# One PSUM bank per token window: samples in the padding, two sample slots per core

## The chip, the cores and the metric

The kernel runs on the 8 cores of one Trainium2 chip, each with its own TensorE (PE), VectorE (DVE), ScalarE (ACT), GpSimd (POOL) and SyncE (SP). The cores do not talk to each other. The time is that of the slowest core, in device microseconds.

## What is computed

One inference step of a decoder of two layers: 512 prompt tokens and 8 single-token samples with a paged cache share the weights. Layer 0 mixes tokens by stick-breaking attention, layer 1 by a causal convolution of 31 taps. Model width 1024, 16 heads of 64, feed-forward width 2816, all in fp32. Around each mixer stand two half-step feed-forward blocks and a gated per-layer embedding:

```
xp = xp + 0.5 * swiglu(rmsnorm(xp, norm_ffn1[i]), ...)      # the same for the samples xs
q, k, v = qkv_project(rmsnorm(x, norm_mix[i]), ...)         # q and k normed per head
z = q . k / sqrt(64) + bias
a[t, s] = sigmoid(z[t, s]) * prod over s < j < t of (1 - sigmoid(z[t, j])),  s < t
x = x + (a @ v) @ attn_w_o                                  # layer 1: x + conv_module(...)
x = x + 0.5 * swiglu(rmsnorm(x, norm_ffn2[i]), ...)
x = x + sigmoid(rmsnorm(x, norm_ple[i]) @ ple_w_gate[i]) * (p[i] @ ple_w_proj[i])
```

A sample attends to 512 cached positions, four pages of 128, which its page table names. Outputs are both token groups, the new keys and values, and the convolution's state.

## The kernel before, in words

Core c answers for 64 prompt tokens and sample c. What the attention needs from other tokens it computes itself: the first feed-forward block of layer 0 and its keys and values run on a window of 512 prompt tokens that ends with the core's own, with the sample as column 512 and padding up to 516. Everything after the attention runs on 96 active columns: 94 prompt tokens (64 and a halo of 30 for the convolution), the sample, one unused.

Every weight is split into two fp32r halves, `w_hi` (ScalarE, `hi`) and `w_lo` (VectorE, `lo`), and every product is three matmuls: hi by hi, lo by hi, hi by lo. `window_tile` (L514) makes one 128 x 128 weight tile times the window. As 516 fp32 columns do not fit in a bank of PSUM, an output has a slot of two banks with 258 columns in each, and each of the three products is two matmuls with the same weights. The feed-forward block has 44 gate and up tiles of 8 k each and 8 x 22 down tiles; keys and values have 16 tiles of 8 k. Three slots rotate in the feed-forward block, two in the attention; `slot_free` waits until VectorE has evacuated the older one.

In the attention every engine walks the same list, the table `STEPS`: `half` t is half a key or value tile on TensorE, and behind each half stand the pieces that follow it. VectorE evacuates a tile at each odd half, and takes its pieces strictly in order. The pieces that matter here:

- `sums`: squares of a key tile summed per head on TensorE (`head_sums`, L626), copied by VectorE, turned into a factor on ScalarE; `keys` applies it.
- `scores`, `turned`, `out`: one head of the prompt: scores (L666), two sigmoids on ScalarE, a scan (L1397) and a product (L1403) on VectorE, the transpose (L677), the product with the values (L687).
- `value_t`: a value tile transposed by TensorE and copied by ScalarE.
- `spread`: TensorE copies the sample's query to all partitions (`query_spread`, L641) and VectorE scales it into `q_bc` (L1390).
- `page`: GpSimd has gathered a page of cached keys (L1744) and multiplied it by `q_bc` (L1752); VectorE sums per head into `zs` (`page_scores`, L1412). The two buffers of `page` alternate: the gather of page g+1 is issued after the product of page g and after the reduction of page g-1.
- `softplus`, `later`: the sample's log weights and their sums over later positions; ScalarE then makes the weights `aw` (L1046).
- Four pages of V are gathered into four buffers; GpSimd multiplies each by `aw` (L1766) and adds them up (L1769). `sample` sums over partitions on TensorE (L704), `sampled` puts the result beside the heads.

Of the kernel before, what the change touches and what calls it, by code (L numbers as in the profile page):

```python
# [38 lines left out]
A = QN + 2  # L39
T = SEQ + 4  # L40
HALF = T // 2
# [31 lines left out]
NVEC = COL_QROW + HD  # L73
NCONST = 5 * P


# [26 lines left out]
def raw_places():  # L103
# [35 lines left out]
    14: (("lo", 0), ("keys", 2), ("keys", 3), ("out", 1), ("scores", 3), ("turned", 2), ("page", 2),),  # L139
    15: (("value_t", 2),),  # L140
    16: (("out", 2), ("turned", 3), ("scores", 4),),
    17: (("hi", 0), ("page", 3),),
    18: (("lo", 0), ("out", 3), ("turned", 4), ("scores", 5),),
    19: (("sums", 4), ("sums", 5), ("softplus", 0),),
    20: (("keys", 4), ("keys", 5), ("value_t", 3), ("scores", 6),),
    21: (("turned", 5), ("out", 4), ("hi", 0), ("turned", 6), ("scores", 7), ("scores", 8),),
    22: (("lo", 0), ("out", 5), ("turned", 7),),
    23: (("later", 0), ("out", 6), ("turned", 8), ("scores", 9), ("sums", 6), ("out", 7), ("sums", 7),),
# [5 lines left out]
    29: (("scores", 15), ("hi", 0), ("out", 11), ("turned", 13), ("sample", 0),),  # L154
    30: (("lo", 0), ("sampled", 0), ("value_t", 6), ("turned", 14),),
    32: (("out", 12), ("out", 13), ("turned", 15), ("value_t", 7), ("out", 14), ("out", 15), ("hi", 0), ("lo", 0),),
# [79 lines left out]
def build_program():  # L236
# [6 lines left out]
    xt = dram("xt", [P, KD, T])  # L243
# [11 lines left out]
    out_k = dram("out_k", [P, KD, OWN + 2], kind="ExternalOutput")  # L255
    out_v = dram("out_v", [OWN, D], kind="ExternalOutput")
    out_vs = dram("out_vs", [P, KD], kind="ExternalOutput")
    out_g = dram("out_g", [P, KD, HALO], kind="ExternalOutput")
    out_s = dram("out_s", [P, KD, HALO], kind="ExternalOutput")

    ctx = ExitStack()
    with ctx:
# [20 lines left out]
        v_s = sb("v_s", [P, KD])  # L283
        page_t = sb("page_t", [P, PG], I32)
        row_t = sb("row_t", [P, PG], I32)
        index = sb("index", [P, PG], I32)
# [6 lines left out]
        ident, ones, head_ones, from_here, sel = (con[:, n * P:(n + 1) * P] for n in range(5))  # L293
# [8 lines left out]
        ROW = T * 4  # L302
        R_H, R_A, R_T = KD * ROW, 3 * KD * ROW, 3 * KD * ROW + 2 * max(PARTS) * ROW

        x, h_hi, h_lo, a_hi, a_lo, r_bc, sq, gr, prod, acc, ur = stage_memory(
            0, ("x", [P, KD, T], F32), ("h_hi", [P, KD, T], F32R), ("h_lo", [P, KD, T], F32R),
            ("a_hi", [P, max(PARTS), T], F32R), ("a_lo", [P, max(PARTS), T], F32R), ("r_bc", [P, T], F32),
            ("sq", [P, 2, T], F32), ("gr", [P, 2, T], F32), ("prod", [P, 2, T], F32), ("acc", [P, T], F32), ("ur", [P, T], F32))

        before, = stage_memory(R_T + 5 * ROW, ("before", [P, P], F32))  # L310

        k_t, = stage_memory(0, ("k_t", [P, KD, T], F32))
        v_tok, q_tok, sg_m, sg_p, zs, ls, sps, runs, aw = stage_memory(
            R_A, ("v_tok", [P, PG, D], F32), ("q_tok", [A, D], F32), ("sg_m", [P, 2, SEQ], F32), ("sg_p", [P, 3, SEQ], F32),
            ("zs", [P, PG, NH], F32), ("ls", [P, PG, NH], F32), ("sps", [P, PG, NH], F32), ("runs", [P, PG, NH], F32),
            ("aw", [P, PG, NH], F32))
# [13 lines left out]
        taps_s, = stage_memory(R_P, ("taps_s", [P, KD, TAPS], F32))  # L330
        (b_hi, b_lo, sg, pm, y_raw, y_b, y_n, c_f, c_hi, c_lo, s_conv, p_t, p_hi, p_lo, taps) = stage_memory(
# [3 lines left out]
            ("c_lo", [P, KD, A], F32R), ("s_conv", [P, KD, TAPS], F32),  # L335
# [48 lines left out]
        def halves(row):  # L384
            return row.rearrange("p (b n) -> p b n", b=2)
# [1531 lines left out]
```

## Time and profile before

| what | value |
|---|---|
| median of 3 runs | 995.48 us (994.59 to 996.32) |
| the profiled execution | 994.66 us |
| its span, on the slowest core | 993.1 us (the cores: 985.9 to 993.1) |
| mean granted TensorE clock | 0.986 |
| busy: PE, DVE, ACT, POOL | 939.0, 641.3, 480.9, 100.3 us |
| weights streamed by SP | 179 MB in 52.8% of 16 DMA engines' time |

The profile is one execution, taken on the slowest core. Times are microseconds from the span's start. Matmuls are pipelined, so that a row's duration is longer than the distance from one start to the next; a pace is read from starts. The first feed-forward block ends at about 404 us, queries are projected until 418 us, and keys, values and attention fill the time to 584 us.

### The profile page before, as it was taken

How to read it: one execution, taken by the hardware profiler on the slowest of the kernel's cores; microseconds unless marked ns; L12 is line 12 of the kernel's file. 1: busy time of each engine (PE TensorE's matmuls, PEld its weight loads, DVE VectorE, ACT ScalarE, POOL GpSimd, SP SyncE). 2: the span in 40 equal slices, each digit the busy share in tenths (PEclk: the TensorE clock that was granted, in tenths of full speed). 3: DMA queues.
4: the chain of work that ended last, by engine and by line, in shares of the span. 5: the costliest groups of instructions: out<-in, count | busy, mean ns of one | idle time of the engine just before them, and what ended most of it. 6: DMA issues, size and time to landing. Idle time of an engine off the chain costs nothing.

```text
span 993.1 us, 15606 instructions; the slowest of 8 cores (985.9 to 993.1 us)
## 1 busy us (share of the span) xinstructions
PE 939.0 (95%) x6022; PEld 786.8 (79%) x6022; DVE 641.3 (65%) x526; ACT 480.9 (48%) x490; POOL 100.3 (10%) x64
## 2 busy tenths in 40 slices
PE   3999999999999999999999889999899989699997
PEld 3999999999999999798877676777567655466774
DVE  6644423444323446756655558989988887888996
ACT  3422211322212233543656247777787675567775
POOL 5000000000000004404205201000000006000000
PEclk9999999999999999999989799999999999799999
DMA  8422222222322222541231179999999999299993
GB/s 264 181 85 90 110 99 86 86 85 86 121 92 86 86 86 86 175 165 69 74 124 44 51 236 327 344 346 329 342 345 328 344 344 347 41 315 340 346 337 117
DMA packets 28967, 187.67 MB, mean 189 GB/s; under 512 B 4592, under 2 KB 4912, under 8 KB 7264
## 3 DMA queue, kind: packets, MB, share of 16 engines
q1 hardware_dynamic: 24992, 178.99, 52.8%
q0 software_dynamic: 1408, 4.89, 1.7%
q10 hardware_dynamic: 2496, 2.81, 1.0%
q8 instruction: 49, 0.80, 0.3%
q14 instruction: 22, 0.18, 0.1%
HBM read 185.50 MB, written 1.18 MB: 188 GB/s over the span
## 4 chain that ended last, share of the span: by engine, by line
PE 74%; DVE 11%; DMA 5%; issue 5%; ACT 4%; ACTq 0%; DVEq 0%; SPq 0%
PE ps L514 45%; PE ps L588 22%; DVE w_lo L1282 5%; DMA w_raw<-weights 4%; PE ps L666 2%; PE ps L599 2%; ACT w_hi L909 2%; DMA x<-xt 1%; DVE sg_m L1397 1%; PE ps L687 1%; DVE y_raw L1639 1%; PE ps L626 1%; PE ps L677 1%; PE ps L780 0%; DVE stats L1293 0%
## 5 line engine op out<-in xcount | busy, mean ns | idle before, releaser
L1282 DVE TENSOR_TENSOR w_lo<-w_raw,w_hi 128x2048 fp32r<-128x2048 f32 x107 | 244.3, 2292 | 58.4 <-ACT w_hi L909 57.7
L909 ACT ACTIVATE w_hi<-w_raw 128x2048 fp32r<-128x2048 f32 x107 | 204.0, 1910 | 105.9 <-PE ps L514 74.2
L514 PE MATMUL ps<-h_hi,w_hi 128*128 128x258 f32 x960 | 199.3, 289 | 17.4 <-DVE h_lo L1288 15.5
L514 PE MATMUL ps<-h_lo,w_hi 128*128 128x258 f32 x960 | 195.8, 286 | 0.0
L514 PE MATMUL ps<-h_hi,w_lo 128*128 128x258 f32 x960 | 195.1, 285 | 0.0
L514 PEld LDWEIGHTS ps<-h_hi,w_hi 128*128 128x128 f32 x960 | 151.0, 192 | 21.1 <-issue 20.7
L514 PEld LDWEIGHTS ps<-h_lo,w_hi 128*128 128x128 f32 x960 | 151.7, 192 | 0.0
L514 PEld LDWEIGHTS ps<-h_hi,w_lo 128*128 128x128 f32 x960 | 150.8, 192 | 0.0
L1282 DVE TENSOR_TENSOR w_lo<-w_more,w_hi 128x2048 fp32r<-128x2048 f32 x57 | 129.7, 2288 | 16.8 <-ACT w_hi L909 16.1
L588 PE MATMUL ps<-w_hi,n_hi 128*96 128x512 f32 x312 | 124.6, 399 | 9.7 <-DVE n_lo L1514 5.6
L588 PE MATMUL ps<-w_hi,n_lo 128*96 128x512 f32 x312 | 123.0, 394 | 0.0
L909 ACT ACTIVATE w_hi<-w_more 128x2048 fp32r<-128x2048 f32 x57 | 108.9, 1913 | 27.9 <-PE ps L588 21.1
L588 PE MATMUL ps<-w_lo,n_hi 128*96 128x512 f32 x312 | 122.1, 391 | 0.0
L588 PEld LDWEIGHTS ps<-w_hi,n_hi 128*96 128x96 f32 x312 | 50.2, 161 | 35.3 <-issue 16.0
L1336 DVE TENSOR_TENSOR ur<-ps,r_bc 128x516 f32<-128x516 f32 x22 | 15.3, 695 | 91.9 <-PE ps L514 91.9
L514 PE MATMUL ps<-a_lo,w_hi 128*128 128x258 f32 x352 | 71.1, 283 | 0.0
L514 PE MATMUL ps<-a_hi,w_hi 128*128 128x258 f32 x352 | 71.1, 283 | 0.0
L514 PE MATMUL ps<-a_hi,w_lo 128*128 128x258 f32 x352 | 71.0, 283 | 0.0
L969 ACT ACTIVATE a_hi<-prod 128x516 fp32r<-128x516 f32 x22 | 14.0, 636 | 113.0 <-DVE prod L1341 113.0
L588 PEld LDWEIGHTS ps<-w_lo,n_hi 128*96 128x96 f32 x312 | 50.7, 162 | 22.0
L588 PEld LDWEIGHTS ps<-w_hi,n_lo 128*96 128x96 f32 x312 | 50.2, 161 | 19.0
L514 PEld LDWEIGHTS ps<-a_lo,w_hi 128*128 128x128 f32 x352 | 54.8, 190 | 0.0
(210 smaller groups left out, 1147.2 us busy)
## 6 DMA issues: line engine op xcount, KB each, us to landing
w_raw<-weights SPq DMA_DIRECT2D x109, 1024.0 KB, 11.7
w_more<-weights SPq DMA_DIRECT2D x60, 1024.0 KB, 15.9
x<-xt ACTq DMA_DIRECT2D x4, 516.0 KB, 10.5
w_raw<-weights SPq DMA_DIRECT2D x2, 512.0 KB, 7.4
out_y<-x_tok SPq DMA_DIRECT2D x2, 192.0 KB, 2.3
con<-consts SPq DMA_DIRECT2D x1, 320.0 KB, 8.5
out_k<-k_t ACTq DMA_DIRECT2D x1, 264.0 KB, 5.8
out_v<-v_tok ACTq DMA_DIRECT2D x1, 192.0 KB, 3.9
```

The source lines that it names most:

```text
L514: ins = pe.matmul(ps[:, s + b, 0:HALF], wt[:, pair_slot(u), w], mv[:, k, b * HALF:(b + 1) * HALF], start=first and n == 0, stop=last and n ...
L588: ins = pe.matmul(out, st[:, k, :], wt[:, pair_slot(u), w0:w0 + width], start=first and n == 0, stop=last and n == 2)
L599: ins = pe.matmul(ps[0:A, bank, 0:width], full[:, k, :], raw(u)[:, w0:w0 + width], start=first, stop=last)
L626: ins = pe.matmul(ps[:, banks_of(o) + b, 0:HALF], head_ones, prod[:, m % 2, b * HALF:(b + 1) * HALF], start=True, stop=True)
L666: pe.matmul(ps[0:QN, 4 + h % 2, :], q_t[r, hp, 0:QN], k_t[r, hp, 0:SEQ], start=True, stop=False)
L677: ins = pe.transpose(ps[:, 6, c * QN:(c + 1) * QN], sg_p[0:QN, h % 3, c * P:(c + 1) * P], ident[0:QN, 0:QN])
L687: ins = pe.matmul(ps[r, 7, 0:QN], v_tok[:, c, h * HD:(h + 1) * HD], a_t[:, h % 2, c, :], start=c == 0, stop=c == PG - 1)
L909: act.activation(w_hi[:, n % SPLIT, :], raw(u), ACT.Copy).then_inc(split_hi, 1)
L969: act.activation(a_hi[:, f, :], prod[:, q % 2, :], ACT.Copy).then_inc(a_hi_ok, 1)
L1282: dve.tensor_tensor(w_lo[:, n % SPLIT, :], raw(SPLITS[n]), w_hi[:, n % SPLIT, :].bitcast(F32), ALU.subtract).then_inc(split_lo, 1)
L1336: dve.tensor_tensor(halves(ur[:, :]), slot(o + 1), halves(r_bc[:, :]), ALU.mult).then_inc(evac, 1)
L1397: dve.tensor_tensor_scan(row, row, zero_row, 1.0, ALU.mult, ALU.max).then_inc(scan_ok, 1)
```

## The change

The window is 512 columns and fits in one bank. The sample moves into the window itself: for cores 0 to 6 the first columns are padding ahead of the prompt, and samples sit in columns 0 and 1 of it. Core 7 has no padding, so there are two sample slots per core (`NS`): core 0 carries samples 0 and 7, cores 1 to 6 their own twice, core 7 a spare copy whose results are dropped (its columns are prompt tokens). A factor `kept` zeroes the values of the sample columns for the prompt's heads. The active columns are 94 tokens and the two samples, so 96 as before; before the attention small copies bring the two columns of `h_hi`, `h_lo` and `x` to the end of the window.

```diff
-                    for b in range(2):
-                        ins = pe.matmul(ps[:, s + b, 0:HALF], wt[:, pair_slot(u), w], mv[:, k, b * HALF:(b + 1) * HALF],
-                                        start=first and n == 0, stop=last and n == 2)
+                    ins = pe.matmul(slot(o), wt[:, pair_slot(u), w], mv[:, k, 0:SEQ], start=first and n == 0, stop=last and n == 2)
...
-                if 2 < o < OUT_XT:
-                    pe.wait_ge(evac, o - 2)
+                if WINDOW_BANKS <= o < OUT_XT:
+                    pe.wait_ge(evac, o - WINDOW_BANKS + 1)
...
-                for b in range(2):
-                    ins = pe.matmul(ps[:, 6 + b, :], sel[0:A, :], q_tok[:, b * NB:(b + 1) * NB], start=True, stop=True)
-                ins.then_inc(qb_mm, 1)
+                for s, bank in enumerate(SPREAD_BANKS):
+                    for b in range(2):
+                        ins = pe.matmul(ps[:, bank + b, :], sel[s][0:A, :], q_tok[:, b * NB:(b + 1) * NB], start=True, stop=True)
+                    ins.then_inc(qb_mm, 1)
...
+            dve.wait_ge(evac, OUT_XT)
+            dve.tensor_copy(x[:, :, SEQ:T], x[:, :, 0:NS]).then_inc(x_copied, 1)
...
-            def query_spread():
-                dve.wait_ge(qb_mm, 1)
+            def query_spread(s):
+                dve.wait_ge(qb_mm, s + 1)
+                if s:
+                    dve.wait_ge(kq_ok, PG * s)
...
-            pool.wait_ge(qb_ok, 1)
-            for g in range(PG):
+            for g in range(NS * PG):
+                if g % PG == 0:
+                    pool.wait_ge(qb_ok, g // PG + 1)
...
-    9: (("hi", 0),),
-    10: (("value_t", 1), ("page", 1), ("scores", 1), ("lo", 0), ("scores", 2), ("turned", 0),),
-    12: (("out", 0),),
+    9: (("hi", 0), ("page", 1),),
+    10: (("value_t", 1), ("scores", 1), ("lo", 0), ("scores", 2), ("turned", 0), ("page", 2),),
+    12: (("out", 0), ("page", 3), ("spread", 1),),
```

In the rest of the table pages 4 to 7 stand at steps 14, 15, 16 and 18 (pages 2 and 3 stood at 14 and 17). `later` moves from step 23 to step 20, with a new piece `weights` that makes `aw` there with two table loads of its own (before, it was made behind the last sums at step 23). `sample` moves from step 29 to 31 and `sampled` from 30 to 32. The value copy on ScalarE becomes two instructions, and everything of the samples (scores, weights, convolution state, outputs) has two slots.

VectorE around steps 9 to 13, before (`zs<-page` is a page's reduction, `gr` and `sq` the evacuation of a key and a value tile, `sg_m` and `sg_p` a head's scan and product):

```order
L1412 TENSOR_REDUCE zs<-page 128x16
L1397 SCALAR_TENSOR_TENSOR sg_m<-sg_m,zero 94x512
L1403 TENSOR_TENSOR sg_p<-sg_p,sg_m 94x511
L1282 TENSOR_TENSOR w_lo<-w_raw,w_hi 128x2048
L1397 SCALAR_TENSOR_TENSOR sg_m<-sg_m,zero 94x512
L1403 TENSOR_TENSOR sg_p<-sg_p,sg_m 94x511
L1456 TENSOR_TENSOR gr<-ps,r_bc 128x516
L1456 TENSOR_TENSOR sq<-ps,r_bc 128x516
L1465 COPY prod<-ps 128x516 x2
```

The same stretch of VectorE now:

```order
L1438 TENSOR_REDUCE zs<-page 128x16
L1423 SCALAR_TENSOR_TENSOR sg_m<-sg_m,zero 94x512
L1429 TENSOR_TENSOR sg_p<-sg_p,sg_m 94x511
L1300 TENSOR_TENSOR w_lo<-w_raw,w_hi 128x2048
L1423 SCALAR_TENSOR_TENSOR sg_m<-sg_m,zero 94x512
L1429 TENSOR_TENSOR sg_p<-sg_p,sg_m 94x511
L1438 TENSOR_REDUCE zs<-page 128x16
L1481 TENSOR_TENSOR gr<-ps,r_bc 128x512
L1438 TENSOR_REDUCE zs<-page 128x16
L1416 SCALAR_TENSOR_TENSOR q_bc<-ps,vec 128x1024
L1481 TENSOR_TENSOR sq<-ps,r_bc 128x512
L1490 COPY prod<-ps 128x512 x2
```

Two page reductions and the second query spread now stand ahead of the value tile's evacuation and the copies of the head sums.

GpSimd from the first page of V on, before (`page`, `page_2`, `page_3` are the buffers):

```order
L1744 DMA page<-cache_v,index 128x1024 x2
L1744 DMA page_2<-cache_v,index 128x1024
L1744 DMA page_3<-cache_v,index 128x1024
L1766 TENSOR_TENSOR page<-page,aw 128x1024 x2
L1769 TENSOR_TENSOR page<-page 128x1024
L1766 TENSOR_TENSOR page_2<-page_2,aw 128x1024
L1769 TENSOR_TENSOR page<-page,page_2 128x1024
L1766 TENSOR_TENSOR page_3<-page_3,aw 128x1024
L1769 TENSOR_TENSOR page<-page,page_3 128x1024
```

The first sample's share of it now:

```order
L1796 TENSOR_TENSOR page<-page,aw 128x1024 x2
L1800 TENSOR_TENSOR page<-page 128x1024
L1769 DMA page<-cache_v,index 128x1024
L1796 TENSOR_TENSOR page_2<-page_2,aw 128x1024
L1800 TENSOR_TENSOR page<-page,page_2 128x1024
L1769 DMA page_2<-cache_v,index 128x1024
L1796 TENSOR_TENSOR page_3<-page_3,aw 128x1024
L1800 TENSOR_TENSOR page<-page,page_3 128x1024
L1769 DMA page_3<-cache_v,index 128x1024
```

Between the sums, gathers for the second sample's pages are issued into the buffers that have come free; its four products, three sums and one more gather follow.

## Rows read from the trace of the kernel before

**Rows 1.** The page: busy shares, and the chain that ended last by line.
```profile
PE 939.0 (95%) x6022; PEld 786.8 (79%) x6022; DVE 641.3 (65%) x526; ACT 480.9 (48%) x490; POOL 100.3 (10%) x64
...
PE ps L514 45%; PE ps L588 22%; DVE w_lo L1282 5%; DMA w_raw<-weights 4%; PE ps L666 2%; PE ps L599 2%; ACT w_hi L909 2%; DMA x<-xt 1%; DVE sg_m L1397 1%; PE ps L687 1%; DVE y_raw L1639 1%; PE ps L626 1%; PE ps L677 1%; PE ps L780 0%; DVE stats L1293 0%
```

**Rows 2.** Stages: length, busy (instructions) of PE PEld DVE ACT POOL, clock, DMA, GB/s.
```profile
60.00:390.00 330.00, 330.00 (x2737) 330.00 (x2736) 134.62 (x129) 79.14 (x71) 7.28 (x7) 1.00 0.27 93
...
418.00:500.00 82.00, 80.99 (x602) 71.69 (x601) 53.47 (x51) 37.33 (x54) 20.83 (x10) 1.00 0.35 120
500.00:536.00 36.00, 33.77 (x222) 27.38 (x221) 17.28 (x26) 22.14 (x35) 3.32 (x2) 0.91 0.22 83
536.00:556.00 20.00, 15.96 (x116) 12.82 (x115) 17.66 (x10) 6.01 (x12) 16.23 (x6) 0.99 0.22 66
556.00:584.00 28.00, 25.79 (x172) 20.13 (x170) 9.99 (x13) 10.43 (x22) 0.00 (x0) 0.82 0.27 87
584.00:993.00 409.00, 382.31 (x1682) 259.90 (x1682) 352.90 (x247) 287.61 (x260) 21.06 (x10) 0.99 0.91 306
```

**Rows 3.** The same view, window matmuls (L514) alone, 100 to 390 us.
```profile
100.00:390.00 290.00, 290.00 (x2406) 290.00 (x2405) 1.00 0.27 94
```

**Rows 4.** Timeline of PE (start, duration, what): active projections of 512 columns.
```profile
699.97 0.39 PE L588 MATMUL ps<-w_hi,n_hi 128*96 128x512 f32 x1
...
702.98 0.40 PE L588 MATMUL ps<-w_hi,n_lo 128*96 128x512 f32 x1
```

**Rows 5.** Timeline of PE: query spread, third and fourth head sums, sample product.
```profile
444.19 1.88 PE L641 MATMUL ps<-q_tok,con 96*128 96x512 f32 x4
...
469.55 2.05 PE L626 MATMUL ps<-prod,con 128*128 128x258 f32 x8
...
569.71 1.87 PE L704 MATMUL ps<-con,page 128*128 128x1 f32 x16
```

**Rows 6.** Timeline of POOL: pages 2 and 3 of K, first and last of V.
```profile
456.87 0.97 POOL L1744 DMA_INDIRECT page<-cache_k,index  x1 [4.52 <-DVE zs L1412]
460.95 2.99 POOL L1752 TENSOR_TENSOR page<-page,q_bc 128x1024 f32<-128x1024 f32 x1 [3.11 <-DMA page<-cache_k,index]
464.09 3.45 POOL L1744 DMA_INDIRECT page<-cache_k,index  x1 [0.15 <-issue]
473.88 2.94 POOL L1752 TENSOR_TENSOR page<-page,q_bc 128x1024 f32<-128x1024 f32 x1 [6.33 <-DMA page<-cache_k,index]
...
532.68 4.13 POOL L1766 TENSOR_TENSOR page<-page,aw 128x1024 f32<-128x1024 f32 x2 [33.84 <-ACT aw L1046]
...
547.82 4.84 POOL L1769 TENSOR_TENSOR page<-page 128x1024 f32<-128x1024 f32 x1
```

**Rows 7.** Timeline of DVE, 446 to 551 us, single instructions.
```profile
446.19 1.22 DVE L1390 SCALAR_TENSOR_TENSOR q_bc<-ps,vec 128x1024 f32<-128x1024 f32 x1 [0.37 <-PE ps L641]
...
460.53 1.22 DVE L1397 TENSOR_TENSOR_SCAN sg_m<-sg_m,zero 94x512 f32<-94x512 f32 x1 [2.71 <-ACT sg_m L1019]
...
468.00 0.69 DVE L1403 TENSOR_TENSOR sg_p<-sg_p,sg_m 94x511 f32<-94x511 f32 x1 [0.17 <-DVE sg_m L1397]
...
469.54 0.70 DVE L1456 TENSOR_TENSOR sq<-ps,r_bc 128x516 f32<-128x516 f32 x1 [0.25 <-PE ps L514]
...
480.59 1.21 DVE L1412 TENSOR_REDUCE zs<-page 128x16 f32<-128x1024 f32 x1
...
497.95 0.70 DVE L1456 TENSOR_TENSOR sq<-ps,r_bc 128x516 f32<-128x516 f32 x1 [0.20 <-PE ps L514]
...
550.35 3.39 DVE L1397 TENSOR_TENSOR_SCAN sg_m<-sg_m,zero 94x512 f32<-94x512 f32 x1
```

**Rows 8.** Stages as in rows 2: a wait of PE and the time behind it.
```profile
551.00:556.00 5.00, 1.34 (x11) 1.16 (x10) 4.20 (x4) 0.00 (x0) 1.66 (x1) 0.98 0.62 210
556.00:566.00 10.00, 10.00 (x35) 6.27 (x34) 1.64 (x2) 3.47 (x7) 0.00 (x0) 0.50 0.10 21
```

**Rows 9.** Timeline of ACT: a table load.
```profile
527.91 1.28 ACT L1067 ACT_TABLE_LOAD   x1
```

More of the change, by code:

```diff
@@ L543, in stat @@
                 for part in sums:
-                    for b in range(2):
-                        ins = pe.matmul(ps[:, 6 + b, 0:HALF], ones, part[:, b * HALF:(b + 1) * HALF],
-                                        start=part is acc, stop=part is sums[-1])
+                    ins = pe.matmul(ps[:, 6, :], ones, part[:, :], start=part is acc, stop=part is sums[-1])
                 ins.then_inc(stat_mm, 1)
@@ L624, in head_sums @@
                 pe.wait_ge(k_sq, m + 1)
-                for b in range(2):
-                    ins = pe.matmul(ps[:, banks_of(o) + b, 0:HALF], head_ones, prod[:, m % 2, b * HALF:(b + 1) * HALF],
-                                    start=True, stop=True)
-                finish(ins, o)
+                finish(pe.matmul(slot(o), head_ones, prod[:, m % 2, :], start=True, stop=True), o)
             def queries_turned():
@@ L701, in sample_values @@
                 slot_free(o)
[L702 to L704 removed]
+                pe.wait_ge(pv_ok, NS * (2 * PG - 1))
+                for s in range(NS):
+                    for m in range(KD):
+                        ins = pe.matmul(ps[:, banks_of(o), s * KD + m:s * KD + m + 1], value_sums[s][:, m * P:(m + 1) * P], ones[:, 0:1],
+                                        start=True, stop=True)
                 finish(ins, o)
@@ L719, in _ @@
                     queries_turned()
-                elif what == "spread":
+                elif what == "spread" and n == 0:
                     query_spread()
@@ L1888, with before, samples_of, window @@
-    x_of = window(a["x_prompt"][0], a["x_sample"][:, 0], SEQ, T)
-    p_of = [window(a["p_prompt"][n, 0], a["p_sample"][n, :, 0], QN, A) for n in range(2)]
+    def before(prompt, c, n):
+        end = (c + 1) * OWN
+        have = prompt[max(0, end - n):end]
+        return np.concatenate([np.zeros((n - have.shape[0], prompt.shape[1]), np.float32), have])
+    def samples_of(c):
+        return [c, CORES - 1] if c == 0 else [min(c, CORES - 2)] * NS
+    def window(c):
+        x = before(a["x_prompt"][0], c, SEQ)
+        if c < CORES - 1:
+            x[0:NS] = a["x_sample"][samples_of(c), 0]
+        return x
@@ L1890, with embeddings, vecs_of @@
+    def embeddings(c, n):
+        return np.concatenate([before(a["p_prompt"][n, 0], c, QN), a["p_sample"][n, samples_of(c), 0]])
+    def vecs_of(c):
+        kept = np.ones((P, 1), np.float32)
+        if c < CORES - 1:
+            kept[0:NS] = 0.0
+        return np.concatenate([vecs, kept], axis=1)
     maps = []
     for c in range(CORES):
+        state = np.stack([features(a["state_conv"][0, n]) for n in samples_of(c)], axis=2)
         maps.append({
-            "weights": units, "vecs": vecs, "consts": consts, "mask": mask, "taps_all": taps, "rows": rows,
+            "weights": units, "vecs": vecs_of(c), "consts": consts, "mask": mask, "taps_all": taps, "rows": rows,
```

313 lines of the change are left out of this document (166 added, 147 removed).

## The prediction

> **What bounds the kernel now.** I read the busy shares first, then the chain that ended last, then the stages, then single engines in the attention stage. TensorE is busy 939.0 of 993.1 us and its window matmuls (L514) alone are 45% of the chain [rows 1]. The stages differ [rows 2]. From 60 to 390 us (first feed-forward block on all 516 columns) TensorE is busy without a gap and VectorE 134.62 of 330 us, so only TensorE's pace counts. From 418 to 500 us (keys, values and first heads) TensorE is still busy 80.99 of 82 us: there is no slack, and whatever holds it is paid in full. From 536 to 584 us it is not: it is busy 15.96 of 20 us in a stretch in which GpSimd runs 16.23 us, and then runs 28 us at a mean granted clock of 0.82. After 584 us weights stream at 306 GB/s with 0.91 of the DMA engines' time, and the change leaves that part nearly alone. So the change has to be priced in two stages: up to 418 us it touches the bound, in 418 to 584 us it adds work beside a TensorE that cannot wait.
>
> **The matmuls.** A window tile and k cost six matmuls of 258 columns, three of 512 afterwards. 2406 of the old ones fill 290 us, 120.5 ns each [rows 3], so a pair costs 241.1 ns. The nearest row for the new one is the active projection, 512 columns against 96 stationary ones: 13 starts from 699.97 to 702.98 us, 231.5 ns each [rows 4]. That saves 9.6 ns per pair. The bounds: if what the old instruction costs beyond its columns (120.5 less 258/2.4 = 107.5, 13.0 ns) is per instruction, the new one costs 213.3 + 13.0 = 226.3 ns and saves 14.8; if time goes by columns, it costs 239.2 and saves 1.9. I take 9.6, from the row with the same columns. The feed-forward block has 22 x 16 + 176 = 528 tile-k's times 3, 1584 pairs; the first 24 wait for VectorE anyway. 1560 x 9.6 = **-15.0 us** (-3.0 to -23.1). Keys and values have 384 pairs, 3.7 us, of which about a third falls into waits found below: **-2.5 us** (0 to -5.7).
>
> The Trainium skill (TensorE: Matmul & The Clock Gate, Part 1, "Wait — 56ns, not 53.3ns?") has a start-to-start time of N/2.4 plus about 2.5 ns. By it a pair costs 220 ns, the new matmul 215.8, and the block would save 4.2 x 1560 = 6.6 us. The rows above disagree with it at both sizes, and they decide.
>
> **A second spread.** The step `spread` now sends both samples' queries through TensorE at once. The one spread is a row of 1.88 us [rows 5] on a TensorE without slack: **+1.7 us**, since part of the row overlaps what follows.
>
> **The cache pages of K.** This is the term that decides. GpSimd handles pages one after the other: it starts the gather of page g+1 only when page g is multiplied and the page before is reduced on VectorE, since there are two buffers. Before, four pages had their reductions at steps 8, 10, 14 and 17 of the schedule; now eight stand at 8, 9, 10, 12, 14, 15, 16 and 18, and VectorE waits in order at each.
> A quick cycle is page 2's: gather at 456.87, product from 460.95, ended at 463.94, so 7.1 us. A slow one is page 3's: gather at 464.09 (3.45 us instead of 0.97), product from 473.88 to 476.82, 12.7 us [rows 6]; VectorE worked beside it until 468.69, in page 2's it was mostly idle [rows 7].
> Up to there the changed order asks the same of GpSimd, so page 3's product ends at about 476.8 on this time axis. VectorE ends the head of step 10 at 468.69, then has the added reduction of page 2 (1.21) and a key tile's evacuation (0.70): it stands at page 3 at 470.6 and waits 6.2 us. Then the reduction (1.21) and the second query spread (1.22) come before the value tile's evacuation, which was at 469.54 and is now at 479.3 [rows 7]. Queued behind VectorE's wait are that evacuation, both copies of the head sums and the next weight split; TensorE's second head sum needs the bank, and its sums at 469.55 started without any wait [rows 5]. So nearly all of 9.7 us is lost.
> Four cycles follow: page 7's product ends between 476.8 + 4 x 7.1 = 505.2 and 476.8 + 4 x 12.7 = 527.6. VectorE would come to it at 497.95 [rows 7] + 9.7 = 507.7. While VectorE waits it does not disturb GpSimd, so two cycles are quick; the other two begin beside its work and end beside its wait, and I give each half of the surcharge: 510.8, which is 3.1 us of waiting, and 1.2 for the reduction. An idle TensorE then gets the low clock: after the gap at 551 to 556 us it ran ten us at 0.50 [rows 8]. I count 1 of the 5 us that this can cost, as VectorE is late by then anyway. Together 9.7 + 4.3 + 1 = **+15 us** (4 by the first rival, to 36 with four slow cycles and the clock in full).
>
> The Trainium skill (SBUF — State Buffer, "SBUF: two separate sides") says that GpSimd and VectorE share a port pair as an exclusive lock, taken by VectorE instructions with two SBUF inputs or in a two-port mode. By it page 3's gather would be free once the product at 468.00 ends, at 468.7, and with the 3.1 us that page 2's gather needed after its issue the product would start at 471.8; the row has 473.88, so evacuations out of PSUM seem to hold it too. By the rule page 3 would be 2 us earlier and the K term 13 us.
>
> **The weights and the V pages.** The weights of the sample are made at step 20 instead of 23, with two table loads of ScalarE of their own, 1.28 us each [rows 9], ahead of a head's sigmoids: **+2 us** (0 to 3). GpSimd then has eight products, six sums and four more gathers instead of four products and three sums, which took from 532.68 to 552.66 us [rows 6]. While they run, VectorE's scan of 1.22 us takes up to 3.39 [rows 7], and TensorE lost 4.0 us in 536 to 556 plus half a clock after it. The second twenty us lie earlier, beside key and value tiles, where VectorE is busy 17.28 of 36 us [rows 2]: **+3 us** (0 to 9). Sums of V are wanted by step 31 instead of 29; the new block is some twice the old 20 us plus four gathers, about 45 us, and already step 29 (569.71) came 72 us after step 19 (497.95), so nobody waits for it [rows 5, 7].
>
> **The rest.** The sample's output product doubles, 1.87 us [rows 5]: **+1.9 us**. The copies of the two sample columns before the attention, the doubled convolution of the samples and smaller instructions: **+0.9 us** (0 to 2). The split of each value copy on ScalarE in two lies beside an engine that is busy 37.33 of 82 us [rows 2], and counts nothing; were that cover gone, eight more instructions of the kind are under 6 us, at the 0.70 us of an evacuation.
>
> **The sum**: -15.0 - 2.5 + 1.7 + 15 + 2 + 3 + 1.9 + 0.9 = +7.0 us on the profiled execution's 994.66 us (span 993.1 and 1.6 around it): 1001.7; the median of the runs is 0.8 higher, so **1002.4 us**.
>
> **Rivals.** *The pages are in time.* If every gather runs at the quick pace because VectorE is mostly idle there, page 3 ends at 471.2, the value tile is 4.1 us late, and page 7 ends at 499.6, ahead of VectorE at 502: no further wait. Then -15.0 - 3.7 + 1.7 + 4 + 2 + 1 + 1.9 + 0.9 = -7.2, **988 us**. For it: GpSimd's gathers at 0.97 us whenever VectorE is idle. Against it: page 3's own row, which ends before anything in the order has changed for it. It holds if that product ends before about 473.
> *Half and half.* Two of the waits shrink: 993.5 to 997.5 us.
> *The wider matmul is no cheaper.* By columns the gain is 3.0 us, the K term stays: **1014 us**. Against it stands the row of 231.5 ns.
> *The fixed part vanishes.* If one weight load per 512 columns hides entirely, 213.3 ns, a pair saves 27.8 and the block 43 us: **970 us** with all waits. No row comes near it.
>
> **How the numbers follow.** The forecast 0.50, pages in time 0.28, half and half 0.13, no cheaper 0.06, fixed part vanishing 0.03. A change within 0.2% (2 us) is about what a measurement of this kernel can tell from none. Faster holds the second and the last case, 0.31; same 0.13; slower the forecast and the fourth, 0.56. The forecast's own range is 998 to 1012; the range of eight in ten takes in most of the pages in time: 985 to 1012.
>
> **What would show it.** The window matmul's starts 231 ns apart (right), 226 or 239 (the bounds). The second block of keys beginning about 16 us earlier than 418 us. VectorE idle before its fourth page reduction for about 6 us, released by GpSimd, and TensorE idle before the third and fourth head sums; the end of page 7's product about 93 us after the keys begin. If VectorE never waits for a page product, the K term is wrong; if the wait is there and TensorE does not stop, its cover is larger than I read.

## The result, and the profile after

| | before | changed |
|---|---|---|
| median of 4 runs | 995.9 us | 1012.12 us (1010.53 to 1012.51) |
| ratio, 95% interval | | 1.0142 (1.0087 to 1.0198) |
| the profiled execution, its span | 994.66, 993.1 us | 1012.17, 1010.3 us |
| mean granted TensorE clock | 0.986 | 0.963 |

The change makes the kernel slower by 1.4% by the ratio, and by 16.2 us by the medians. The forecast was 1002.4 us with a range of 985 to 1012: the sign is right, the time lies at the range's upper end, 0.1 us outside, and 9.7 us above the forecast. (Of one experiment below, two of the four runs were disturbed on one die and are left out, so it has no interval.) The page's busy shares and chain, which answer to [rows 1]:

```profile
PE 935.6 (93%) x4052; PEld 683.7 (68%) x4052; DVE 656.7 (65%) x533; ACT 486.0 (48%) x502; POOL 133.8 (13%) x83
...
PE ps L524 43%; PE ps L597 21%; DVE w_lo L1300 5%; DMA w_raw<-weights 4%; ACT w_hi L920 2%; PE ps L608 2%; PE ps L675 1%; DMA page<-cache_k,index 1%; DMA x<-xt 1%; PE ps L696 1%; DVE y_raw L1664 1%; PE ps L636 1%; DVE sg_m L1423 1%; PE ps L686 1%; POOL page L1778 0%
```

A third of TensorE's instructions are gone, GpSimd works 134 us instead of 100, and two lines stand among the chain's largest that did not: the gather of K pages and GpSimd's product (L1778). By stages, as [rows 2] (columns as there; the first row is the feed-forward block, keys and values begin at 400.2, the attention ends at 597):

```profile
60.00:375.00 315.00, 315.00 (x1368) 256.60 (x1367) 134.13 (x131) 78.80 (x72) 8.60 (x7) 1.00 0.27 97
400.20:500.00 99.80, 83.85 (x351) 57.99 (x349) 60.63 (x55) 38.10 (x58) 32.02 (x17) 0.92 0.35 118
500.00:536.00 36.00, 24.41 (x93) 16.14 (x93) 22.22 (x17) 14.88 (x24) 25.59 (x15) 0.78 0.27 94
536.00:556.00 20.00, 17.50 (x58) 9.90 (x59) 11.48 (x12) 10.90 (x14) 14.15 (x6) 0.75 0.24 79
556.00:598.00 42.00, 39.91 (x225) 30.57 (x224) 18.29 (x22) 16.20 (x37) 0.00 (x0) 0.87 0.66 127
598.00:1010.00 412.00, 385.78 (x1682) 261.34 (x1681) 353.15 (x247) 287.80 (x260) 21.62 (x10) 0.97 0.91 300
```

TensorE was busy 80.99 of 82 us in the first attention stage; now it is busy 83.85 of 99.8. The gain sits in front of that. Window matmuls alone (L524), as [rows 3]:

```profile
100.00:375.00 275.00, 275.00 (x1196) 224.27 (x1195) 1.00 0.27 96
```

That is 229.9 ns for one matmul of 512 columns, against 241.1 for a pair before. The loss is four waits of TensorE. Its timeline (a row ends with the idle time ahead of it and what ended that; L636 are head sums, L686 a transpose, L696 an output):

```profile
461.69 2.05 PE L636 MATMUL ps<-prod,con 128*128 128x512 f32 x2 [8.30 <-DVE sq L1481]
...
497.36 2.04 PE L636 MATMUL ps<-prod,con 128*128 128x512 f32 x2 [6.36 <-DVE sq L1481]
...
518.13 0.70 PE L686 MATMUL ps<-con,sg_p 94*128 94x94 f32 x3 [6.58 <-ACT a_t L1045]
...
537.56 0.70 PE L696 MATMUL ps<-a_t,v_tok 128*64 128x94 f32 x3 [6.22 <-DVE o_lo L1433]
```

The first is the one that was predicted; at the second a wait was predicted too, with another cause. VectorE's timeline, with the rows that answer to [rows 7] (L1438 a page's reduction, L1416 the second query spread, L1481 a tile's evacuation, L1300 a weight split, L1423 and L1429 a head's scan and product):

```profile
451.37 0.68 DVE L1481 TENSOR_TENSOR gr<-ps,r_bc 128x512 f32<-128x512 f32 x1
458.49 1.22 DVE L1438 TENSOR_REDUCE zs<-page 128x16 f32<-128x1024 f32 x1 [6.45 <-POOL page L1778]
459.62 1.22 DVE L1416 SCALAR_TENSOR_TENSOR q_bc<-ps,vec 128x1024 f32<-128x1024 f32 x1
460.75 0.68 DVE L1481 TENSOR_TENSOR sq<-ps,r_bc 128x512 f32<-128x512 f32 x1
...
488.61 4.15 DVE L1300 TENSOR_TENSOR w_lo<-w_raw,w_hi 128x2048 fp32r<-128x2048 f32 x1 [2.69 <-ACT w_hi L920]
...
494.83 1.21 DVE L1438 TENSOR_REDUCE zs<-page 128x16 f32<-128x1024 f32 x1
496.15 0.29 DVE L1443 TENSOR_TENSOR zs<-zs,vec 128x128 f32<-128x128 f32 x1
496.39 0.69 DVE L1481 TENSOR_TENSOR sq<-ps,r_bc 128x512 f32<-128x512 f32 x1
...
510.61 2.94 DVE L1423 TENSOR_TENSOR_SCAN sg_m<-sg_m,zero 94x512 f32<-94x512 f32 x1 [3.83 <-ACT sg_m L1034]
513.73 2.51 DVE L1429 TENSOR_TENSOR sg_p<-sg_p,sg_m 94x511 f32<-94x511 f32 x1 [0.17 <-DVE sg_m L1423]
...
530.10 4.95 DVE L1429 TENSOR_TENSOR sg_p<-sg_p,sg_m 94x511 f32<-94x511 f32 x1 [0.17 <-DVE sg_m L1423]
```

VectorE stands 6.45 us at the fourth page (steps 12 and 13), then reduces it and makes the second spread, and only then evacuates the value tile on which TensorE's head sum waits. At 488.61 a weight split takes 4.15 us instead of 2.28, beside GpSimd's product of page 7, and a page's reduction still stands between it and the value tile's evacuation: the second wait. At 510.61 and 530.10 scans and products of heads take two to seven times their usual 1.22 and 0.69 us, beside GpSimd's work on V: the third and fourth wait. GpSimd's timeline, as [rows 6], around pages 3 to 7 of K and at the start of V:

```profile
445.72 3.45 POOL L1769 DMA_INDIRECT page<-cache_k,index  x1
456.05 2.34 POOL L1778 TENSOR_TENSOR page<-page,q_bc 128x1024 f32<-128x1024 f32 x1 [6.87 <-DMA page<-cache_k,index]
458.53 0.97 POOL L1769 DMA_INDIRECT page<-cache_k,index  x1
462.53 2.37 POOL L1778 TENSOR_TENSOR page<-page,q_bc 128x1024 f32<-128x1024 f32 x1 [3.03 <-DMA page<-cache_k,index]
...
488.21 2.40 POOL L1778 TENSOR_TENSOR page<-page,q_bc 128x1024 f32<-128x1024 f32 x1 [3.17 <-DMA page<-cache_k,index]
...
508.71 3.76 POOL L1796 TENSOR_TENSOR page<-page,aw 128x1024 f32<-128x1024 f32 x2 [7.19 <-ACT aw L1061]
512.62 3.07 POOL L1800 TENSOR_TENSOR page<-page 128x1024 f32<-128x1024 f32 x1
```

With each of the four waits the granted clock fell to 0.50 (1.2 of 2.4 GHz) for 10.2 us, as in these stretches (columns as in [rows 2]):

```profile
457.20:467.40 10.20, 5.71 (x12) 3.84 (x13) 7.11 (x7) 3.99 (x5) 6.87 (x4) 0.50 0.15 51
494.80:505.00 10.20, 6.69 (x13) 4.24 (x14) 5.49 (x13) 4.82 (x8) 3.78 (x4) 0.50 0.71 252
```

So there were two theories when the experiments began. **A**: the second slot's work on GpSimd holds VectorE (by order at the K pages, by slowing it at the V pages), VectorE holds TensorE, and the low clock behind each wait adds to it. **Rivals**: the waits come from the weights at step 20 or the new slots; the low clock is the cost, or costs nothing; the work itself is too much for VectorE.

### The profile page after: what moved, and what is told of

Same layout as the page of the kernel before. It is cut to its first block, busy times and chain, and to the rows that moved or that the text cites. A ratio compares the mean times of both kernels' runs of the same rounds, so it can differ in the third digit from the quotient of the medians.

```text
span 1010.3 us, 11738 instructions; the slowest of 8 cores (1000.5 to 1010.3 us)
## 1 busy us (share of the span) xinstructions
PE 935.6 (93%) x4052; PEld 683.7 (68%) x4052; DVE 656.7 (65%) x533; ACT 486.0 (48%) x502; POOL 133.8 (13%) x83
## 4 chain that ended last, share of the span: by engine, by line
PE 72%; DVE 11%; DMA 7%; issue 5%; ACT 4%; POOL 0%; ACTq 0%; DVEq 0%; POOLq 0%; SPq 0%
PE ps L524 43%; PE ps L597 21%; DVE w_lo L1300 5%; DMA w_raw<-weights 4%; ACT w_hi L920 2%; PE ps L608 2%; PE ps L675 1%; DMA page<-cache_k,index 1%; DMA x<-xt 1%; PE ps L696 1%; DVE y_raw L1664 1%; PE ps L636 1%; DVE sg_m L1423 1%; PE ps L686 1%; POOL page L1778 0%
## 5 line engine op out<-in xcount | busy, mean ns | idle before, releaser
L1300 DVE TENSOR_TENSOR w_lo<-w_raw,w_hi 128x2048 fp32r<-128x2048 f32 x107 | 246.5, 2312 | 60.9 <-ACT w_hi L920 60.0
L524 PE MATMUL ps<-h_hi,w_hi 128*128 128x512 f32 x480 | 195.7, 408 | 16.3 <-DVE h_lo L1306 13.5
L524 PE MATMUL ps<-h_lo,w_hi 128*128 128x512 f32 x480 | 192.3, 401 | 0.0
L524 PE MATMUL ps<-h_hi,w_lo 128*128 128x512 f32 x480 | 191.9, 400 | 0.0
L1300 DVE TENSOR_TENSOR w_lo<-w_more,w_hi 128x2048 fp32r<-128x2048 f32 x57 | 129.6, 2288 | 15.9 <-ACT w_hi L920 15.2
L524 PEld LDWEIGHTS ps<-h_hi,w_hi 128*128 128x128 f32 x480 | 92.0, 192 | 45.2 <-issue 24.3
L524 PEld LDWEIGHTS ps<-h_lo,w_hi 128*128 128x128 f32 x480 | 92.2, 192 | 21.8 <-issue 1.0
L524 PEld LDWEIGHTS ps<-h_hi,w_lo 128*128 128x128 f32 x480 | 92.0, 192 | 21.2
L597 PEld LDWEIGHTS ps<-w_hi,n_hi 128*96 128x96 f32 x312 | 50.3, 161 | 35.8 <-issue 16.2
L524 PE MATMUL ps<-a_hi,w_hi 128*128 128x512 f32 x176 | 68.6, 390 | 0.0
L524 PE MATMUL ps<-a_lo,w_hi 128*128 128x512 f32 x176 | 68.5, 389 | 0.0
L524 PE MATMUL ps<-a_hi,w_lo 128*128 128x512 f32 x176 | 68.5, 389 | 0.0
L597 PE MATMUL ps<-w_hi,b_hi 128*96 128x512 f32 x132 | 52.7, 399 | 0.5 <-DVE w_lo L1300 0.4
## 6 DMA issues: line engine op xcount, KB each, us to landing
w_raw<-weights SPq DMA_DIRECT2D x109, 1024.0 KB, 11.2
```

The lines of the kernel that those rows point to most:

```text
L524: ins = pe.matmul(slot(o), wt[:, pair_slot(u), w], mv[:, k, 0:SEQ], start=first and n == 0, stop=last and n == 2)
L597: ins = pe.matmul(out, st[:, k, :], wt[:, pair_slot(u), w0:w0 + width], start=first and n == 0, stop=last and n == 2)
L1300: dve.tensor_tensor(w_lo[:, n % SPLIT, :], raw(SPLITS[n]), w_hi[:, n % SPLIT, :].bitcast(F32), ALU.subtract).then_inc(split_lo, 1)
```

## The experiments

Each kernel is told by its ratio to the kernel before on the same chip, since the chips differ, and by two times out of its trace, medians over the eight cores: **F** from the first window matmul to the first key matmul, **A** from there to the end of the last head's output. What follows to the span's end, **R**, is 410.0 us before and 411.6 in the changed kernel.

| kernel | ratio (95%) | F | A |
|---|---|---|---|
| before | 1 | 405.4 | 164.8 |
| changed | 1.0142 (1.0087 to 1.0198) | 388.7 | 194.1 |
| one slot's pages | see text | 388.7 | 167.1 |
| one slot's V | 1.0042 (0.9992 to 1.0092) | 388.7 | 185.2 |
| one slot's K | 0.9971 (0.9914 to 1.0028) | 388.7 | 175.3 |
| matmul in halves | 1.0297 (1.0268 to 1.0326) | 402.1 | 196.0 |
| waits filled | 1.0161 (1.0119 to 1.0203) | 388.8 | 192.9 |
| V on TensorE | 1.0210 (1.0174 to 1.0247) | 388.8 | 199.3 |
| V on TensorE, K later | 1.0117 (1.0080 to 1.0155) | 388.7 | 190.9 |
| V on VectorE | 1.0151 (1.0026 to 1.0275) | 388.7 | 197.9 |
| V on VectorE, K late | 0.9972 (0.9921 to 1.0024) | 388.7 | 177.7 |
| the same, K products of slot 1 on VectorE | 0.9968 (0.9925 to 1.0010) | 388.8 | 177.5 |
| the same, six places for V | 0.9891 (0.9822 to 0.9959) | 388.7 | 171.0 |
| the same, all products on VectorE | 0.9959 (0.9913 to 1.0005) | 388.7 | 173.2 |

### Which pages cost what: one slot, one slot's V, one slot's K

```diff
-            for g in range(NS * PG):
+            for g in range(PG):
...
-            for s in range(NS):
+            for s in range(1):
                 total = value_pages[VALUE_PLACES[s][0]]
```

The first hunk (with before's places for the four reductions) leaves out slot 1's K pages, the second its V pages.

> The second slot's pages are left out: GpSimd gathers, multiplies and adds only the four pages of K and four of V of slot 0, the second query spread is dropped, and VectorE's page reductions stand at steps 8, 10, 14 and 17 again as before the change; slot 1 takes slot 0's scores and sums. Everything else of the change stays (one-bank matmuls, weights at step 20, two columns of outputs). Theory A (GpSimd's second slot holds VectorE, VectorE holds TensorE, and each wait draws the low clock): the waits of 8.3, 6.4 and 6.2 us ahead of TensorE's instructions at 461.69, 497.36 and 537.56 us go, and their 10.2 us at half clock with them; about 30 us less than the changed kernel, 980 to 984 us, faster than the kernel before by 12 to 16 us. Theory B (the weights at step 20 with their table loads, or the one-bank order of matmuls and slots, cause the waits): within 8 us of the changed kernel, 1004 to 1012 us, and waits of over 5 us stay in front of the head sums.

> Of the second slot only the V pages are left out (four V gathers, four products, three sums of GpSimd; slot 1 takes slot 0's sum). All eight pages of K stay in their places. Theory A: the waits of 8.3 us at 461.69 and 6.4 us at 497.36 stay, that of 6.2 us at 537.56 with the low clock behind it goes: 9 to 12 us less than the changed kernel, 1000 to 1003 us. Rival V (contention of the V pages is the main cost): over 18 us less, under 994 us.

> Of the second slot only the K pages and the second query spread are left out: four page reductions at steps 8, 10, 14 and 17, slot 1 takes slot 0's scores. All eight pages of V stay. Theory A: TensorE's waits at the head sums (8.3 and 6.4 us) go with their low clock (2.8 and 3.8 us), those at the transpose of 518.13 and the output of 537.56 us stay: some 19 to 22 us less than the changed kernel, 990 to 993 us. Rival V: under 8 us less, above 1004 us.

All three came out as theory A expected. Without the second slot's pages the kernel took 981.45 and 982.2 us, some 30 us less than the changed kernel and 14 less than the one before; without its V pages 1000.3 us, without its K pages 992.44. In A the K pages cost 194.1 - 175.3 = 18.8 us, the V pages 194.1 - 185.2 = 8.9, both 27.0: the two add up nearly. TensorE's waits at the head sums stay exactly where K stays (timeline of the run without slot 1's V) and go where it goes; the wait at an output stays where V stays (timeline of the run without slot 1's K):

```profile
462.55 1.19 PE L636 MATMUL ps<-prod,con 128*128 128x512 f32 x1 [7.30 <-DVE sq L1481]
```

```profile
519.18 1.17 PE L696 MATMUL ps<-a_t,v_tok 128*64 128x94 f32 x6 [5.07 <-DVE o_lo L1433]
```

The third wait (518.13 us in the changed kernel) is there even with one slot, since the weights at step 20 start slot 0's V right beside head 6's scan (run with one slot, timelines of PE and VectorE):

```profile
500.11 0.86 PE L686 MATMUL ps<-con,sg_p 94*128 94x94 f32 x4 [6.38 <-ACT a_t L1045]
```

```profile
492.58 2.95 DVE L1423 TENSOR_TENSOR_SCAN sg_m<-sg_m,zero 94x512 f32<-94x512 f32 x1 [3.31 <-ACT sg_m L1034]
```

Theory A stands for the second slot; the rival with the weights and slots as the cause falls, except for that one wait. Its cost was not measured by itself: A with one slot exceeds A before by 2.3 us, and the savings at the matmuls are in that too.

### The matmul by itself

```diff
-                    ins = pe.matmul(slot(o), wt[:, pair_slot(u), w], mv[:, k, 0:SEQ], ...)
+                    for b in range(2):
+                        c = slice(b * SEQ // 2, (b + 1) * SEQ // 2)
+                        ins = pe.matmul(slot(o)[:, c], wt[:, pair_slot(u), w], mv[:, k, c],
+                                        start=first and n == 0 and b == 0, stop=last and n == 2 and b == 1)
```

> The changed kernel with every window matmul in two of 256 columns side by side in the same bank, the same weights for both, as before the change in number of instructions; all else as changed. The matmul term by itself. Theory A: what the wider matmul saves (a pair of 258 columns took 241 ns, one of 512 columns takes about 231) is the price of the second instruction, so a pair costs 239 to 241 ns again, the first feed-forward block takes 1584 x 8 to 10 = 12 to 16 us longer and keys and values 1 to 3 us: 1024 to 1030 us. Rival C (time goes by columns, the saving comes from 4 fewer columns or from the slots in one bank): within 4 us of the changed kernel, and matmuls 116 ns apart.

This came out as theory A expected: F grows by 13.4 us, 8.5 ns for each of 1584 pairs, and A by 1.9. Its window matmuls alone, on core 5:

```profile
100.00:375.00 275.00, 275.00 (x2302) 275.00 (x2302) 1.00 0.27 93
```

119.5 ns each, 238.9 a pair, where the single one takes 229.9. So 9 of the 11.2 ns saved against the kernel before are the second instruction's, and 2.2 came with the four columns fewer and the slots in one bank, which this run does not part; the rival that time goes by columns falls.

### The low clock

```diff
+            def filled(rounds, bank=2):
+                for _ in range(rounds):
+                    pe.matmul(ps[:, bank, :], h_hi[:, 0, 0:P], h_hi[:, 1, 0:SEQ], start=True, stop=True)
```

> The changed kernel with matmuls that nobody reads ahead of TensorE's four long waits: 32 of 512 columns before the head sums of key tile 3, 24 before those of tile 5, 25 before the transpose of head 6, 24 before the output of head 6; 0.23 us each, so 5.6 to 7.4 us of work in waits of 6.2 to 8.3 us. Theory A (each wait lets the granted clock fall, and the half clock behind it costs 2.8 + 3.8 + 3.7 + 4.2 = 14.5 us on top of the waits): the waits end when they ended before, the stretches at 0.50 behind them are gone, and the kernel takes 10 to 15 us less than the changed one, 997 to 1002 us. Rival D (the clock falls for another reason, or TensorE's time behind the waits is hidden, since VectorE is late there anyway): the time stays within 4 us of the changed kernel or rises.

The expectation missed, and rival D came true: A falls by 1.2 us only, and the ratio does not fall. Of the four stretches that were at 0.50, the first and the third are at full clock, the second and the fourth at 0.69 and 0.68 (the first two, windows of that run):

```profile
457.00:467.00 10.00, 8.60 (x39) 6.20 (x38) 6.67 (x6) 3.59 (x5) 6.20 (x4) 1.00 0.18 54
495.00:505.00 10.00, 5.69 (x12) 3.19 (x11) 5.17 (x13) 4.45 (x8) 3.79 (x4) 0.69 0.74 223
```

Yet the next wait ends no earlier: the head sum that started at 497.36 us starts at 498.70 here, and keys begin at 400.6 us on that core, 0.4 later than on the other. TensorE reaches it sooner and waits longer. So this half of theory A fell as far as the run goes, with two stretches lifted and two shortened: in this stage VectorE sets the time, and a slower TensorE fits into its lag. R is 413.9 us in this run, 2.3 more than in the changed kernel; why is open.

### Taking V away from GpSimd

First to TensorE, which takes a page of V as weights and the slot's `aw` as two moving columns:

```diff
+                for m in range(KD):
+                    for n in range(PG):
+                        ins = pe.matmul(ps[:, banks_of(o), 2 * m:2 * m + 2], value_pages[n][:, m * P:(m + 1) * P],
+                                        aw[:, s, n, 2 * m:2 * m + 2], start=n == 0, stop=n == PG - 1)
```

> GpSimd's products and sums of V are replaced: TensorE multiplies each gathered page of V (as weights, 128 columns at a time) with the weights of its two heads and adds the four pages up in PSUM, 32 matmuls of two columns per slot (slot 0 at step 27, slot 1 at step 31, with the four gathers of slot 1 between them). The K pages stay in the changed kernel's places. Theory A: GpSimd no longer works beside VectorE's scans behind step 20, so the wait at 537.56 us (6.2 us and 4.2 us of half clock) goes and the one at 518.13 us shrinks by 3 to 4 us, against 4 to 5 us more of TensorE for twice the small matmuls; the waits at the head sums stay: 1000 to 1004 us. Rival W (the wait at 518.13 us and what follows come from the weights at step 20 alone, contention costs nothing): 1010 us or more.

> As the kernel with V on TensorE, and the K pages later in the order, none of them ahead of a value tile's evacuation: pages 3 to 7 at the ends of steps 14, 15, 16, 18 and 20, the second query spread behind page 3, the log weights at step 23 behind the last head sums, later sums and weights at step 25. Theory A: the waits at the head sums go as well; 20 us less than V on TensorE alone, 978 to 985 us, faster than the kernel before by 11 to 17 us. Rival M (the waits only move to the new places, as GpSimd's eight cycles set the pace): above 995 us, with VectorE waiting for page products over 5 us in steps 14 to 20.

Both missed. In the first, the wait at 537.56 us went and that at 518.13 shrank to 3.0, with a scan of 1.22 us again: over half of that wait is GpSimd's V beside the scan, and the rest stays with V off GpSimd. But 32 such matmuls are 64 rows, as an fp32 product takes two, and last 11.9 us (timeline of PE, then two windows):

```profile
553.84 11.86 PE L717 MATMUL ps<-aw,page 128*128 128x2 f32 x64
```

```profile
553.80:555.90 2.10, 2.10 (x22) 2.10 (x21) 0.26 (x1) 0.56 (x2) 0.00 (x0) 0.99 2.24 66
555.90:565.50 9.60, 9.60 (x47) 9.60 (x47) 0.00 (x0) 0.00 (x0) 0.00 (x0) 0.50 0.33 83
```

The second slot's take 10.3 us, so with two slots that is some 22 us, where the changed kernel's sample product takes 4.75. I had counted rows as matmuls and charged 4 to 5 us. Placing K later took 8.4 us off A here (199.3 to 190.9), not 20; a wait of 4.9 us at the head sums of tile 5 stayed, behind a weight split of 4.24 us.

Then to VectorE, in places where it waited for others:

```diff
+                dve.tensor_tensor(by_head, by_head, aw[:, s, g, :].unsqueeze(2).broadcast_to([P, NH, HD]), ALU.mult).then_inc(pv_ok, 1)
+                if g:
+                    dve.wait_ge(pv_ok, (2 * PG - 1) * s + 2 * g)
+                    dve.tensor_tensor(total, total, value_pages[n], ALU.add).then_inc(pv_ok, 1)
...
-    31: (("sample", 0),),
+    31: (("weighed", 7),),
```

> The products and sums of both slots' V pages move from GpSimd to VectorE (eight products, six sums, some 1.2 us each by the query spread's row of 1,024 columns, 17 us in all), spread over steps 24 to 31, where VectorE waited for others more than half of the time; sample at step 32. K pages and weights stay as in the changed kernel. Theory P (what V costs is GpSimd working beside VectorE and stretching its scans and products, not the amount of work): the wait at 537.56 us goes, the scans take 1.2 us throughout, the two waits at the head sums stay: 8 to 13 us less than the changed kernel, 999 to 1004 us. Rival Q (VectorE is the bound of the whole attention, so 17 us more of it is paid): 1015 to 1030 us.

> As V on VectorE, and slot 1's K pages where VectorE has time: slot 0's four at steps 8, 10, 14 and 17 as before the change, the second query spread behind them, slot 1's at steps 19, 21, 22 and 23, log weights behind the last head sums of step 23, later sums and weights at step 25, V on VectorE from step 26. Theory A with P: the waits at the head sums of steps 13 and 19 go too: 18 to 26 us less than the changed kernel, 986 to 994 us, faster than the kernel before by 2 to 10 us. Rival Q: 1000 us or more, as the work is paid wherever it stands.

> As the one with slot 1's K pages late and V on VectorE, and slot 1's four K products on VectorE as well (about 1.2 us each), so that GpSimd only gathers from step 18 on. Theory P (GpSimd beside VectorE costs more than the work itself): 2 to 5 us less than with these products on GpSimd, 983 to 990 us. Rival Q: 2 to 5 us more.

V on VectorE alone missed (A 197.9, 3.8 us more than in the changed kernel). The mechanism of theory P is there, with scans of 1.22 us throughout and no wait at 537.56 us, but a new wait of 13.5 us at the sample's product took the gain. With slot 1's K late as well, and the weights at step 25, the waits at the head sums shrink to 1.9 us or less and A falls by 20.2 us to 177.7, the largest step of all. Even so the ratio of 0.9972 is not to be told from 1, and the medians on that chip, 1000.06 us against 998.89 before, show no gain where 2 to 10 us were expected. Taking the products of slot 1's K too changed A by 0.2 us: no difference, where theory P had 2 to 5 us less and rival Q as much more. In all three one wait stands at the end. On the slowest core of the last of the three, timelines of GpSimd, VectorE and PE:

```profile
555.03 2.24 POOL L1790 DMA_INDIRECT page<-cache_v,index  x1 [10.97 <-DVE page L1482]
```

```profile
568.67 1.23 DVE L1479 TENSOR_TENSOR page<-page,aw 128x1024 f32<-128x1024 f32 x1 [9.15 <-DMA page<-cache_v,index]
```

```profile
571.37 6.96 PE L714 MATMUL ps<-con,page 128*128 128x1 f32 x32 [13.64 <-DVE page L1482]
```

With four places, the last page of V can be gathered only when a page of its own slot is summed, and the sample's product stands 13.64 us for it (13.5 in the run with V on VectorE alone). The next kernel takes that away.

### Two more places for V

The key tiles' buffers are free from step 24 on:

```diff
-        VALUE_PLACES = ((0, 1, 2, 3), (1, 2, 3, 2))
+        VALUE_PLACES = ((0, 1, 2, 3), (4, 5, 1, 2))
-        value_pages = (page[:, 0, :], page[:, 1, :], page_2[:, :], page_3[:, :])
+        value_pages = (..., *(t[:, :, :].rearrange("p b s -> p (b s)") for t in (gr, prod)))
```

> As the one with slot 1's K products and all V on VectorE, with two more places for pages of V: the key tiles' buffers gr and prod (4 KB each), which are free from step 24 on, take slot 1's first two pages, so that the last page is gathered behind slot 0's third and not behind slot 1's second; V on VectorE in steps 26 to 30, sample at step 31 again. In the run without the two places TensorE stood idle 13.4 us ahead of the sample's output product on core 5, VectorE 9.0 us for the last page, whose gather was issued at 553.45 us and landed at about 566, and the product behind it took 6.6 us at the low clock in place of 4.4. Theory A with P: that wait goes and the low clock with it, 13 to 18 us less than without the two places: 978 to 985 us, 1.0 to 1.8% faster than the kernel before. Rival Q (the order only moves the wait): above 992 us.

> As the one with six places, and slot 0's four K products on VectorE as well: GpSimd multiplies nothing in the attention and only gathers. Theory P (a GpSimd product beside VectorE costs more than the same product on VectorE): 0 to 4 us less than with six places alone. Rival Q (in steps 8 to 17 VectorE has no time left): 2 to 6 us more, with TensorE waiting at the head sums of step 13.

The six places bring 987.86 us (986.77 to 993.38) where the kernel before has a median of 995.33 on that chip, ratio 0.9891 (0.9822 to 0.9959): faster than both kernels, though 3 us outside what was expected. The wait ahead of the sample's product is 3.4 us on the slowest core. A fell by 6.5 us, half of the 13 that were the least expected: I had gone by the slowest core's wait, and the median over the cores is 10.3 us without the two places and 3.3 with them. The slowest core, whose A is 178.8, stood 8.16 us for ScalarE, which was held for 11.82 us in the issue of one output transfer (its timeline; 0.52 us in the run with four places):

```profile
535.18 11.82 ACTq L1069 DMA_DIRECT2D out_v<-v_tok  x1
```

What held it is open. All products on VectorE came out no better: A is 2.2 us longer, where theory P had 0 to 4 us less, and the intervals of the ratios overlap.

## Why the prediction was right in sign and 10 us short

The parts, by the table:

| term | forecast | measured | from |
|---|---|---|---|
| feed-forward block (F) | -15.0 | -16.7 | 405.4 to 388.7 |
| keys' and values' matmuls, weights, sample product, small parts | +2.3 | +2.3 | one slot's pages: 164.8 to 167.1 |
| K pages and second spread | +16.7 | +18.8 | leaving them out |
| V pages of slot 1 | +3 | +8.9 | leaving them out |
| behind the attention (R) | in the small parts | +1.6 | 410.0 to 411.6 |
| sum | +7.0 | +16.2 | medians of the runs |

Left out together, K and V cost 27.0 and not 27.7; with that the measured terms make +14.2. The table's terms are medians over cores while the slowest core sets the time. On that core, number 5 in both profiles, the first window matmul began 1.5 us earlier, F fell by 16.6, A rose by 31.8 and R by 3.5: together the 17.2 us between the two spans. The second row's agreement is partly luck: of its parts only the sum was measured, and the kernel with one slot's pages has the wait of 6.38 us behind step 20, which the forecast has only as the weights' 2 us.

*The matmuls* were right: 229.9 ns against 231.5 forecast, from the row of the same columns [rows 4]. The Trainium skill (TensorE: Matmul & The Clock Gate, Part 1, "Wait — 56ns, not 53.3ns?") has N/2.4 plus about 2.5 ns, 215.8 for this one and 109.2 for 256 columns; the traces show 229.9 and 119.5, and they decide. The two rivals about the matmul are out.

*The K pages* were right in the place of the first wait and nearly in price. VectorE was to wait 6.2 us at the fourth page, it waited 6.45; page 3's product was to end 58.5 us after the keys begin (476.8 on the axis before), it ended at 58.2; page 7's at about 93, it ended at 90.4. The rival "pages in time" needed page 3's end before 473 on that axis and is out. Wrong was what follows: I had VectorE wait 3.1 us at page 7. It did not; TensorE did, 6.36 us, because a weight split beside GpSimd's product took 1.9 us longer and the reduction with its bias stood ahead of the evacuation. That the price came near all the same is in part luck.

*The low clock* was counted as 1 us of the 5 that a fall can cost, since VectorE is late by then. There were four falls, and filling the waits, which lifted two of the stretches and shortened two, brings 1.2 us. The small price was right, though my own theory A went back on it before the experiment.

*The step that failed* is the V pages' term, +3 us with bounds of 0 and 9. I had the second twenty us lie beside a VectorE that is busy 17.28 of 36 us and took that idle time for cover. It is none here: a head goes through scan, product, transpose and output one after the other, so each stretched scan (1.22 to 2.94 us) and product (0.69 to 2.51 and 4.95) is on the way to TensorE's next instruction, whatever share of VectorE is idle. Leaving slot 1's V out gives 8.9 us and takes the wait at 537.56 us away: the price was the upper bound. That and 2 us at K make most of the difference; the extra 1.7 us of the matmuls give a little back. The 1.6 us behind the attention, of which the sum has at most a part in its 0.9 us of small things, cannot be told from nothing: R goes from 409.7 (six places) to 413.9 us (waits filled) in kernels with the same code there.

## What to carry to other kernels

Idle share is no cover for an engine that works in order and in a chain: when a second engine slows its instructions, price each one that stands between two instructions of the bound engine. Put a wait for a slow producer behind, not ahead of, the instructions that others wait for, and count the buffers, since the last transfer can start only when a place is free: moving waits behind brought 20.2 us of A, and two more places 6.5 more. Moving work to an engine with idle time brought nothing by itself here. A low clock behind a wait costs only where the engine behind it is the bound; measure it by filling the wait.

## What the runs showed of the hardware

*VectorE beside GpSimd.* What is called stretched above is waiting. The weight split at 488.61 us began 0.40 us after GpSimd's product and ended 2.15 us after that product's end; undisturbed, a split takes 2.28. The scan at 510.61 ended 1.08 us after GpSimd's second product of V, the head's product at 513.73 ended 0.55 us after GpSimd's first sum; undisturbed they take 1.22 and 0.69. So such an instruction lasts until GpSimd's is over and then about its own time. The Trainium skill (SBUF — State Buffer, "SBUF: two separate sides") has GpSimd and VectorE share a pair of ports as an exclusive lock, which whoever starts first holds for the whole instruction; on VectorE's side it concerns an instruction in a two-port mode or, against a GpSimd instruction that reads SBUF, one with two SBUF inputs. The trace agrees in these three cases.

*Slow gathers.* Of the five gathers of K pages 3 to 7, three landed 3.9 to 4.3 us after their start and two, those at 445.72 and 465.05 us, after 10.2 and 9.3. A part of it is the issue. The rows of both are longer than the 0.97 us of a quick one (3.45 above, and 2.85) and end 0.85 us after a weight split of VectorE (GpSimd's second, then both splits):

```profile
465.05 2.85 POOL L1769 DMA_INDIRECT page<-cache_k,index  x1
```

```profile
446.04 2.28 DVE L1300 TENSOR_TENSOR w_lo<-w_raw,w_hi 128x2048 fp32r<-128x2048 f32 x1
464.45 2.60 DVE L1300 TENSOR_TENSOR w_lo<-w_raw,w_hi 128x2048 fp32r<-128x2048 f32 x1
```

What holds the two slow ones for nearly 4 us more is open. VectorE's work as such does not: beside the gather at 458.53, which landed after 3.9 us, VectorE worked without a gap until 461.43, with a reduction and two instructions out of PSUM. So what the prediction read off page 3, that evacuations out of PSUM seem to hold a gather too, is not borne out, and a gather beside a busy VectorE is slow in some cases only. The time for that page came out all the same.

*The clock.* The granted clock fell to 0.50 while TensorE's rows were without a gap: 2 us after a run of two-column matmuls began (553.84 and 555.90 above).
